# Reciprocal square roots by a power on GpSimd, and SiLU from tanh

**Profile.** One profiled execution on the slowest core, in us unless ns is written; L12 is line 12 of the kernel. 1 busy time (PEld: TensorE's weight loads), 2 busy tenths in 40 slices (PEclk: granted clock), 3 DMA queues, 4 the chain that ended last, 5 costly groups with the idle time before them and its releaser, 6 DMA issues.

```text
span 418.3 us, 7093 instructions; the slowest of 8 cores (407.9 to 418.3 us)
## 1 busy us (share of the span) xinstructions
PE 288.0 (69%) x1900; PEld 151.4 (36%) x1932; DVE 226.5 (54%) x619; ACT 198.6 (47%) x388; POOL 129.0 (31%) x161
## 2 busy tenths in 40 slices
PE   0434315539878877888788888788888786969525
PEld 0201111215434342444444544353444353535212
DVE  0203020553749474848484849493949494858531
ACT  2004221315656455565655657474747474646520
POOL 8002111271243324152424333342333242414120
PEclk9999756859999998999999999998999999999966
DMA  6989999900504040303030303030303020010101
GB/s 134 144 119 244 171 137 158 171 8 0 127 2 126 0 128 2 125 3 126 2 125 2 128 0 125 2 129 0 127 1 127 7 96 34 18 50 4 50 2 51
DMA packets 21943, 31.44 MB, mean 75 GB/s; under 512 B 2928, under 2 KB 17680, under 8 KB 21904
## 3 DMA queue, kind: packets, MB, share of 16 engines
q1 hardware_dynamic: 13584, 23.12, 19.6%
q0 software_dynamic: 8320, 7.86, 14.4%
HBM read 29.40 MB, written 9.44 MB: 93 GB/s over the span
## 4 chain that ended last, share of the span: by engine, by line
PE 58%; DVE 12%; DMA 11%; issue 7%; ACT 5%; another core or an unknown queue 3%; POOL 2%; DVEq 1%; POOLq 0%; ACTq 0%
PE p_pf L502 53%; DMA s_w_in_bf<-w_in 11%; PE p_tp L505 5%; ACT s_mT L517 4%; DVE s_Praw L529 3%; DVE s_qn L529 2%; DVE s_mixed L529 2%; DVE s_ybuf L534 1%; POOL s_mixed L529 1%; DVE s_EBc L529 1%; DVE s_bst L781 1%; POOL s_w_in_bf L493 1%; DVE s_kn L538 1%; DVE s_Tst L538 1%
## 5 line engine op out<-in xcount | busy, mean ns | idle before, releaser
L502 PE MATMUL p_pf<-s_w_in_bf,s_xT 128*128 128x512 bf16 (+1 forms) x738 | 166.7, 373 | 52.8 <-DVE s_Praw L529 23.0
L502 PEld LDWEIGHTS p_pf<-s_w_in_bf,s_xT 128*128 128x128 bf16 x768 | 73.2, 100 | 121.5 <-issue 62.9
L517 ACT ACT_TABLE_LOAD x33 | 42.3, 1283 | 100.8 <-DVE s_Praw L529 84.9
L502 PE MATMUL p_pf<-s_w_out_bf,s_mT 128*128 128x512 bf16 x254 | 63.1, 405 | 15.5 <-ACT s_mT L517 15.4
L529 POOL TENSOR_TENSOR s_qkr<-s_t 128x256 bf16<-128x256 f32 x32 | 22.6, 726 | 155.3 <-DVE s_bst L781 127.1
L529 DVE TENSOR_TENSOR s_ot<-p_pf,s_xs 128x512 f32<-128x512 f32 x32 | 22.1, 692 | 83.4 <-PE p_pf L502 70.7
L502 PEld LDWEIGHTS p_pf<-s_w_out_bf,s_mT 128*128 128x128 bf16 x256 | 25.3, 103 | 48.1 <-issue 25.1
L517 ACT ACTIVATE s_Pbf<-s_Praw,s_negM 128x512 bf16<-128x512 f32 x62 | 39.7, 710 | 5.9 <-DVE s_Praw L529 5.7
L517 ACT ACTIVATE s_xn<-s_xs 128x1024 bf16<-128x1024 f32 x16 | 16.8, 1049 | 34.8 <-DMA s_xs<-x 27.2
L534 POOL TENSOR_SCALAR s_xn<-s_xs,s_ss 128x1024 bf16<-128x1024 f32 x16 | 17.9, 1121 | 46.1 <-ACT s_ss L517 46.1
L534 DVE TENSOR_SCALAR s_ybuf<-p_pf,s_bmv 128x128 f32<-128x128 f32 x64 | 21.9, 405 | 16.2 <-ACT s_bmv L517 16.2
(11 more groups left out here) (76 smaller groups left out, 367.7 us busy)
## 6 DMA issues: line engine op xcount, KB each, us to landing
s_xs<-x SPq DMA_DIRECT2D x16, 512.0 KB, 4.2
out<-s_ot SPq DMA_DIRECT2D x16, 512.0 KB, 3.0
s_w_in_bf<-w_in POOLq DMA_DIRECT2D x5, 1024.0 KB, 39.3
s_cs<-cs SPq DMA_DIRECT2D x16, 128.0 KB, 2.4
s_sn<-sn SPq DMA_DIRECT2D x16, 128.0 KB, 2.9
s_w_out_bf<-w_out POOLq DMA_DIRECT2D x2, 1024.0 KB, 74.8
scr<-s_W_sb SPq DMA_DIRECT2D x1, 1024.0 KB, 22.4
s_w_in_bf<-w_in POOLq DMA_DIRECT2D x1, 512.0 KB, 45.1
```

Of the source, the lines that this page charges most:

```text
L502: e.matmul(R(out), lhsT, rhs, start=start, stop=stop), r=r, w=w, cost=c, lat=0.15)
L517: i_ = S.op("act", lambda e, out=out, in_=in_, func=func, kw=kw: e.activation(R(out), R(in_), func, **kw), r=r, w=w, cost=c, lat=0.1)
```

**Old kernel.**

- time, median of 2 runs: 419.16 us (418.92 to 419.41)
- the profiled execution: 419.95 us, span of its slowest core 418.3 us
- TensorE busy: 288.0 us (69% of the span)
- VectorE busy: 226.5 us (54%)
- ScalarE busy: 198.6 us (47%)
- GpSimd busy: 129.0 us (31%)
- chain that ended last: PE 58%, DVE 12%, DMA 11%, issue 7%, ACT 5%, POOL 2%
- 200 to 300 us, busy: PE 81.08, DVE 66.79, ACT 59.03, POOL 33.29 us

**Computes.**

```python
def rms_norm(x, w, eps=NORM_EPS):
    y = xf * lax.rsqrt(jnp.mean(xf * xf, axis=-1, keepdims=True) + eps)
...
    ro = ((ro - mu) * lax.rsqrt(var + GN_EPS)).reshape(B, S, RET_V) * ret_norm_w
    ro = ro * jax.nn.silu(rg)
    so = sliding_window_attention(...)   # softmax with sinks; q, k through rms_norm
    so = so * jax.nn.silu(sg)
    mixed = jnp.concatenate([ro, so], axis=-1)
    x = x + jnp.einsum('bse,ed->bsd', mixed, w_out)
```

**Change tried.** Each reciprocal root was a logarithm and an exponential on ScalarE; it becomes a multiply-add and a power of -0.5 on GpSimd. It stands three times per tile: for the row norm (1 column), for q and k (10 columns), and for the group norm (4 columns). SiLU was one ScalarE function, and it becomes tanh on ScalarE and one VectorE operation, (tanh(x/2) + 1) x. That is twice the SiLU; the factor goes into the retention norm weights (halved once) and into the softmax denominators (doubled).

```diff
-            S.ops[i_]["tbl"] = "silu" if func == AF.Silu else ("exp" if func in (AF.Exp, AF.Ln) else None)
+            S.ops[i_]["tbl"] = "silu" if func == AF.Silu else ("exp" if func in (AF.Exp, AF.Ln, AF.Tanh) else None)
...
-        def rsqrt_chain(src, ln_out, rs_out, scale, eps_tile, key):
-            act(ln_out, src, AF.Ln, r=[key, "eps"], w=[key], bias=eps_tile[:, 0:1], scale=scale)
-            act(rs_out, ln_out, AF.Exp, r=[key], w=[key], scale=-0.5)
+        def rsqrt_chain(src, tmp_out, rs_out, scale, eps_val, key):
+            n = fsz(src)
+            S.op("pool", lambda e, src=src, tmp_out=tmp_out, scale=scale, eps_val=eps_val:
+                 e.tensor_scalar(tmp_out, R(src), scale, eps_val, ALU.mult, ALU.add), r=[key], w=[key], cost=0.22, lat=0.1)
+            S.op("pool", lambda e, tmp_out=tmp_out, rs_out=rs_out, n=n:
+                 e.tensor_tensor(rs_out, tmp_out, mhalf[:, 0:n], ALU.pow), r=[key, "mhalf"], w=[key],
+                 cost=0.35 + 0.16 * n, lat=0.1)
...
+        memset("pool", mhalf[:, :], -0.5, w=["mhalf"])
...
+            ts("dve", esink2[:, :], esink[:, :], 2.0, None, ALU.mult, ALU.bypass, r=["esink"], w=["esink2"])
+            ts("dve", retw_bc[:, :], retw_bc[:, :], 0.5, None, ALU.mult, ALU.bypass, r=["retw_bc"], w=["retw_h"])
...
-            rsqrt_chain(ssq[b2][:, 0:10], ssq[b2][:, 10:20], ssq[b2][:, 20:30], 1.0 / 64, eps6, sk_)
+            rsqrt_chain(ssq[b2][:, 0:10], ssq[b2][:, 10:20], ssq[b2][:, 20:30], 1.0 / 64, NORM_EPS, sk_)
...
-            act(gate_r[b2][:, :], pb[:, :], AF.Silu, r=[pk], w=[f"gate_r{b2}"])
+            act(gate_r[b2][:, :], pb[:, :], AF.Tanh, r=[pk], w=[f"gate_r{b2}"], scale=0.5)
+            stt(gate_r[b2][:, :], gate_r[b2][:, :], 1.0, pb[:, :], ALU.add, ALU.mult,
+                r=[f"gate_r{b2}", pk], w=[f"gate_r{b2}"])
             tt("pool", gate_r[b2][:, :], gate_r[b2][:, :], retw_bc[:, :], ALU.mult,
...
-            act(gate_s[b2][:, :], pb[:, :], AF.Silu, r=[pk], w=[f"gate_s{b2}"])
+            act(gate_s[b2][:, :], pb[:, :], AF.Tanh, r=[pk], w=[f"gate_s{b2}"], scale=0.5)
+            stt(gate_s[b2][:, :], gate_s[b2][:, :], 1.0, pb[:, :], ALU.add, ALU.mult,
+                r=[f"gate_s{b2}", pk], w=[f"gate_s{b2}"])
...
-            act(bmv[b2][:, 8:12], mv3[:, :, 1], AF.Ln, r=[mvk, "eps"], w=[mvk], bias=eps5[:, 0:1], scale=1.0)
-            act(bmv[b2][:, 12:16], bmv[b2][:, 8:12], AF.Exp, r=[mvk], w=[mvk], scale=-0.5)
+            rsqrt_chain(mv3[:, :, 1], bmv[b2][:, 8:12], bmv[b2][:, 12:16], 1.0, GN_EPS, mvk)
...
-                tt("dve", den[b2][:, g * 4:(g + 1) * 4], po3[:, :, 64], esink[:, g * 4:(g + 1) * 4], ALU.add,
-                   r=[pok, "esink"], w=[dk])
+                stt(den[b2][:, g * 4:(g + 1) * 4], po3[:, :, 64], 2.0, esink2[:, g * 4:(g + 1) * 4], ALU.mult, ALU.add,
+                    r=[pok, "esink2"], w=[dk])
```

More of the change, by code:

```diff
@@ L422, in build_nc @@
         eps5 = sb("eps5", [128, 1])
+        mhalf = sb("mhalf", [128, 16])
+        esink2 = sb("esink2", [128, 8])
         rhsB = sb("rhsB", [32, 8, 256])
@@ L637, in front_gen @@
             act(xn[b2][:, :], xs[t % NXS][:, :], AF.Square, r=[xk], w=[f"xn{b2}", ssk], accum=ss[b2][:, 0:1])
-            rsqrt_chain(ss[b2][:, 0:1], ss[b2][:, 1:2], ss[b2][:, 2:3], 1.0 / D_MODEL, eps6, ssk)
+            rsqrt_chain(ss[b2][:, 0:1], ss[b2][:, 1:2], ss[b2][:, 2:3], 1.0 / D_MODEL, NORM_EPS, ssk)
             ts("pool", xn[b2][:, :], xs[t % NXS][:, :], ss[b2][:, 2:3], 1.0, ALU.mult, ALU.mult,
@@ L699, in front_gen @@
             pb, pk = proj(P_RG)
-            act(gate_r[b2][:, :], pb[:, :], AF.Silu, r=[pk], w=[f"gate_r{b2}"])
+            act(gate_r[b2][:, :], pb[:, :], AF.Tanh, r=[pk], w=[f"gate_r{b2}"], scale=0.5)
+            stt(gate_r[b2][:, :], gate_r[b2][:, :], 1.0, pb[:, :], ALU.add, ALU.mult,
+                r=[f"gate_r{b2}", pk], w=[f"gate_r{b2}"])
             tt("pool", gate_r[b2][:, :], gate_r[b2][:, :], retw_bc[:, :], ALU.mult,
-               r=[f"gate_r{b2}", "retw_bc"], w=[f"gate_r{b2}"])
+               r=[f"gate_r{b2}", "retw_h"], w=[f"gate_r{b2}"])
             yield
             pb, pk = proj(P_SG)
-            act(gate_s[b2][:, :], pb[:, :], AF.Silu, r=[pk], w=[f"gate_s{b2}"])
+            act(gate_s[b2][:, :], pb[:, :], AF.Tanh, r=[pk], w=[f"gate_s{b2}"], scale=0.5)
+            stt(gate_s[b2][:, :], gate_s[b2][:, :], 1.0, pb[:, :], ALU.add, ALU.mult,
+                r=[f"gate_s{b2}", pk], w=[f"gate_s{b2}"])
             yield
```

**Outcome.** Run time went up by 21.0%.

The changed kernel takes 507.42 us (median of 11 runs, 505.97 to 508.42) against 419.16 us (10 runs). The ratio is 1.2105, with a 95% interval of 1.2073 to 1.2137. The prediction was 425 us with a range of 403 to 440 us: the direction was right and the size far too small.

A forecast was written before the change was run, and what follows sets the result against it. The prediction took TensorE's stalls as the bound, the longest chain running from the group norm through GpSimd to the transposes of mixed. 0.3 to 0.9 us more a tile, less relief, 0.35 net, 16 times, near 6 us: 425 us, range 403 to 440.

The forecast's parts named there:

- a slower kernel: Whole kernel: 425 us predicted against 419.16 us before; chances 0.39 slower, 0.33 within 2%, 0.28 faster.
- the loss at the roots on GpSimd: Roots on GpSimd land on the path and queue between its work at 239 to 245 us, where the attention half waits.
- the removed table loads are mostly idle time: ScalarE: 42.3 us of loads go, but it waits 30.1 us in 100 for score adds, so most becomes idle.
- The bound on the root: GpSimd: each root, two short operations, takes 0.6 to 2 us, against some 0.7 us from variance to ybuf before.
- 16.2 us of TensorE work in a tile: Steady tile of about 20.2 us: the matrix engine is busy about 16.2 us, so the change counts where it stalls.
- The step that failed: Roots on GpSimd's path: 0.3 to 0.9 us more a tile, less some relief, about 0.35 us net, 16 times.
- a relief from earlier exponentials: ScalarE's exponentials come earlier without the table load, taking some of the 0.3 to 0.9 us a tile back.
- the two products: Gate products on VectorE: about 0.7 us each, expected to find room in its idle time.
- 3.82 us of idle time ahead of the output add: VectorE's idle time ahead of the output add, 3.82 us, where both gate products should find room.
- The strongest way to the other side: Exponentials end 1.28 us sooner, PSUM banks free sooner, about 0.9 us of stall a tile closes: 404 us; faster 0.28.

**Why the prediction was wrong in size, and the cause.**

**The main cause.** The change made the kernel 88.3 us slower (507.42 against 419.16 us), and the power operations that it puts into GpSimd's queue are what does it. With the roots by a power alone, and the gates as they were, the kernel took 507.25 us. With the gates alone it took 427.06 us. With the full change in an order that has the gate products (the VectorE operations behind tanh) late, putting a multiplication in the power's place, everything else the same, took the time from 509.05 to 443.85 us: the duration of the power is worth 65.2 us there. In the change's own order the same replacement gave back only 19.9 us (487.5 us). There, by the trace, a gate product on VectorE that waits for tanh holds up the second half of the attention output, which also waits for the power, for almost as long: TensorE's wait for the joined heads fell from 53.2 to 47.6 us only. The two delays lie side by side, and the time follows the longer one. The late order moves a few other operations as well, so what the gate product alone hides was not measured.

**How a power becomes that much.** The power over 10 columns takes 1.96 us. It stands in GpSimd's queue ahead of the second attention product, and the normalised q on VectorE needs its result. TensorE's wait for the joined heads grows from 1.01 to 3.26 us in a steady tile, by 31.0 us in all. The power over 4 columns (1.02 us), together with the operations queued around it, lets the group norm's output begin 3.00 us after the variances (250.18 to 253.18 us in the trace after) instead of 0.80 us (239.25 to 240.05 us before). That output reads a PSUM bank for which TensorE then waits another 1.66 us, 22.8 us more in all. Here, too, a second delay lies beside the power: in the new order VectorE does a reduction and the denominators of the second half before that output, and it ends them at 253.09 us, the power at 253.07 us. With the multiplication in the power's place the output still begins 2.45 us after the variances. After the long wait the granted clock is 0.51, and the output projection takes 6.55 instead of 3.61 us, 29.8 us more in all. The three make 83.6 of the 86.8 us by which the slowest core's span grew. Which of the three powers of a tile costs how much was read from the trace and not tried apart.

**What was right.** The prediction forecast a slower kernel, and it put the loss at the roots on GpSimd, delaying the attention half that waits in the same queue. It also said that the removed table loads are mostly idle time: ScalarE did 57.7 us less work, and no run showed a gain from it. With the roots by a power and Silu kept, all 33 loads stayed and the kernel took 507.25 us; with one load, in the full change, it took 507.42 us.

**The bound on the root.** The prediction gave each root 0.6 to 2 us. Multiply-add and power measured 0.75 us for 1 column, 1.2 us for 4 and 2.2 us for 10, so this was nearly right. Its 16.2 us of TensorE work in a tile read 16.49 us in the trace; the sum does not use them.

**The step that failed: 0.3 to 0.9 us more a tile, less a relief from earlier exponentials, 0.35 us net.** The net loss was 5.5 us a tile (88.3 us over 16 tiles), and 7.0 us in a steady tile of the trace.

- The root for q and k, 0.5 us on ScalarE before, was counted at a fraction of its length. Its 2.2 us on GpSimd stood whole in the path, with the attention product behind it, and the wait grew by 2.25 us.
- The late release of the PSUM bank, 1.66 us, had no term.
- The clock had no term, 2.94 us in a steady tile. With 44 useless transposes per tile in the wait, and the roots as late as before, the kernel took 476.23 instead of 507.42 us: the low clock is worth 31.2 us, of which 28.8 us are the shorter projections (64.1 instead of 92.9 us), back at 3.61 us in most tiles.
- The relief did not come. The exponentials did begin 1.28 us sooner behind the score adds (0.77 instead of 2.05 us after the first add begins). But what TensorE waits for at that place are the adds of VectorE themselves, 23.0 us in all before and 20.5 us after.

The Trainium skill, in "TensorE: Matmul & The Clock Gate", Part 1, says that the clock falls to half, 1.2 GHz, when TensorE has idled. The trace agrees, with a granted clock of 0.51 after 3.24 us without a matmul, against 1.00 in the same projection before the change.

**The gates.** That the two products cost VectorE 0.69 us each was right. That they would fit into its 3.82 us of idle time ahead of the output add was right only where the scheduler put them there, as in the kernel with the gates alone, where that idle time fell to 2.37 us. With the roots on GpSimd, whose long assumed costs delay the normalised q in the scheduler's plan, it put the products ahead of it.

**The strongest way to the other side**, 404 us by way of the removed table loads, was not seen in any run. The nearest is 443.85 us, with one table load left, a multiplication in the power's place and the gate products late. It is still 26.4 us above the kernel before (417.42 us, measured beside it), while the gates alone cost 8.5 us (427.06 against 418.54 us, measured beside them). For the rest its trace shows TensorE's wait for the joined heads at 1.70 instead of 1.01 us (8.9 us in all), some 8 us more of waiting for the PSUM bank, and 11.5 us more of projection by the low clock in some tiles. Which of the roots' hand-offs sets this was not tried and stays open.

**What to carry to other kernels.**

Before a small operation goes to another engine, look at what stands behind it in that engine's queue and who waits for that: here powers of 0.56 to 1.96 us, 3.53 us a tile, on an engine that had been busy for 31% of the span, cost 65 us where no second delay stood beside them. A longer wait of TensorE has two prices, the wait itself and the clock of the matmuls that follow; read the granted clock of that stretch before calling a wait small. When removing one suspect gives back little, a second delay may lie beside it: take away both, and each alone, before you acquit the first.

**What the runs showed that was not expected.**

- On GpSimd a power takes 0.56, 1.02 and 1.96 us for 1, 4 and 10 columns of 128 rows, an estimated 0.16 us for each further column (1.40 us over 9), while a multiplication takes 0.19 to 0.21 us for any of them.
- Adding 704 matmuls (44 in each of 16 tiles) made the kernel 31.2 us faster.
- The clock can fall after a shorter wait: with 1.70 us before the transposes and 0.99 us after them, the projection took 3.61 us in five tiles and 4.90 to 5.30 us in nine. Even in the kernel before, one projection took 5.24 us behind waits of 1.01 and 0.99 us that in most tiles left it at 3.61 us. What decides this was not found.
- The table loads go away only when no function needs a second table. With logarithm, exponential and tanh there were 33 loads, with exponential and Silu 33, with exponential and tanh 1. Here, where no wait stood before it, the load began 0.02 us behind the operation before and the next one 0.01 us behind the load, 1.31 us in all, and the measurement decides.
